# Score matmuls of the rope keys' low parts in 64 rows instead of 128

### What does this kernel compute?

```python
def apply_rope(x, cos, sin):
    x1, x2 = xf[..., :QK_ROPE_DIM // 2], xf[..., QK_ROPE_DIM // 2:]
    out = jnp.concatenate([x1 * cos - x2 * sin, x1 * sin + x2 * cos], axis=-1)
...
    s = (jnp.einsum('bqhd,bkhd->bhqk', qn, k_nope)      # 128 rows
         + jnp.einsum('bqhr,bkr->bhqk', qp, k_pe))      # 64 rows
    p = jax.nn.softmax(s.astype(jnp.float32) * scale, axis=-1).astype(v.dtype)
    return jnp.einsum('bhqk,bkhd->bqhd', p, v)
```

### Which lines change?

The eight matmuls of a block with `knh`, `knl` and `kph` stay at 128 rows. The two with `kpl` become two of 64 rows at the end of the block: the first half of the keys takes rows 0 to 63 with `qps`, the second half rows 64 to 127 with `qhi`. For that the order of the doubled columns changes so that each half of the rows holds a whole rope part: rows 0 to 63 of `qps` are the high part, rows 64 to 127 the low part, and `qhi` is the high part in all rows, kept for both query halves. The rotation then swaps groups of 32 rows instead of 64, in four operations instead of two. The sine table, the low-part column and the order of the weights follow.

```diff
--- before.py
+++ after.py
@@ -148,7 +148,7 @@
             ("cl", [P, CT, T], F32R), ("cq", [P, CT, T], F32), ("acc", [P, T], F32))
         _a, _b, knh, knl, rope, qhi = over(
             ("pad6", [P, 4, T], F32), ("pad7", [P, CT, T], F32), ("knh", [P, 2, T], F32R),
-            ("knl", [P, 2, T], F32R), ("rope", [P, 2, HT], F32), ("qhi", [P, HT], F32R))
+            ("knl", [P, 2, T], F32R), ("rope", [P, 2, HT], F32), ("qhi", [P, 2, HT], F32R))
         sb("region3", [P, 15 * T])
 
         psum = ctx.enter_context(nc.psum_tensor("psum", [P, 8, HT], F32))
@@ -904,10 +904,14 @@
                 for half in range(2):
                     t = slice(half * HT, half * HT + HT)
                     for m, (a, b) in enumerate(((qnh, knh[:, par]), (qnh, knl[:, par]), (qnl, knh[:, par]),
-                                                (qps, kph), (qps, kpl))):
-                        mm = pe.matmul(slot(n % 2)[:, t], a[:, g, q], b[:, t], start=m == 0, stop=m == 4)
+                                                (qps, kph))):
+                        mm = pe.matmul(slot(n % 2)[:, t], a[:, g, q], b[:, t], start=m == 0, stop=False)
                         if (half, m) == (0, 0) and (n == 3 or (n == 6 and par == 0)):
                             mm.then_inc(unit_done, 1)
+                for half, a in enumerate((qps, qhi)):
+
+                    t, rows = slice(half * HT, half * HT + HT), slice(ROPE * half, ROPE * half + ROPE)
+                    mm = pe.matmul(slot(n % 2)[:, t], a[rows, g, q], kpl[rows, t], start=False, stop=True)
                 mm.then_inc(s_done, 1)
 
             def turn(pair, par, n):
@@ -1349,7 +1353,7 @@
                 if kind[0] == "R":
                     g = int(kind[1])
                     act.wait_ge(qp_sum, pair * 4 + (2 * par + g + (3 if kind in AHEAD else 1)))
-                    act.activation(qhi[:, :], rope[:, 0, :], ACT.Copy).then_inc(qp_hi, 1)
+                    act.activation(qhi[:, g, :], rope[:, 0, :], ACT.Copy).then_inc(qp_hi, 1)
                     return
                 act.wait_ge(piece_done, number + 1)
                 half = int(kind[1])
@@ -1819,8 +1823,10 @@
             def rotate(src, cosv, sinv, out, tmp, parts, count, signal, mid):
 
                 dve.tensor_tensor(out, src, cosv, ALU.mult).then_inc(mid, 1)
-                dve.tensor_tensor(tmp[0:64, :], src[64:P, :], sinv[64:P, :], ALU.mult)
-                dve.tensor_tensor(tmp[64:P, :], src[0:64, :], sinv[0:64, :], ALU.mult).then_inc(parts, 1)
+                for r in range(4):
+                    to, of = (slice(32 * n, 32 * n + 32) for n in (r, r ^ 1))
+                    last = dve.tensor_tensor(tmp[to, :], src[of, :], sinv[of, :], ALU.mult)
+                last.then_inc(parts, 1)
                 dve.wait_ge(parts, count)
                 dve.tensor_tensor(out, out, tmp, ALU.add).then_inc(signal, 1)
 
@@ -1886,7 +1892,7 @@
 
                     dve.wait_ge(qp_hi, c)
                     dve.wait_ge(qp_sum, c)
-                    dve.scalar_tensor_tensor(qps[:, half, :], f32(qhi[:, :]), col[:, C_LOW:C_LOW + 1],
+                    dve.scalar_tensor_tensor(qps[:, half, :], f32(qhi[:, half, :]), col[:, C_LOW:C_LOW + 1],
                                              rope[:, 0, :], ALU.mult, ALU.add).then_inc(qp_lo, 1)
                     return
                 if kind[0] == "K":
@@ -2031,7 +2037,7 @@
         out += downs(g)
     w = inputs["l0_w_in_2"]
 
-    pe = np.concatenate([QR + KVR + r(a, a + ROPE // 2) for a in (0, 0, ROPE // 2, ROPE // 2)])
+    pe = np.concatenate([QR + KVR + r(a, a + ROPE // 2) for a in (0, ROPE // 2, 0, ROPE // 2)])
     out += [up(w, pe)]
     out += [up(w, r(P * n, P * n + P)) for n in range(CT)]
     g0 = QR + KVR + ROPE
@@ -2062,7 +2068,7 @@
     parts.append(np.stack([np.concatenate([b[CH * h:CH * h + CH] for b in (bf, bb)]) for h in range(HEADS)], 1))
     parts.append(inputs["conv_a"][0].reshape(3, 4, P).transpose(2, 1, 0).reshape(P, 12))
     parts.append(inputs["conv_ffn"][0].reshape(3, 2, FT, P).transpose(3, 2, 1, 0).reshape(P, 6 * FT))
-    parts.append(np.tile(np.repeat(np.array([0, -1], np.float32), 32), 2)[:, None])
+    parts.append(np.repeat(np.array([0, -1], np.float32), 64)[:, None])
     return np.ascontiguousarray(np.concatenate(parts, 1))
 
 
@@ -2082,7 +2088,7 @@
     same = i[:, None] // CH == i[None, :] // CH
     fwd, bwd = same & (i[:, None] <= i[None, :]), same & (i[:, None] >= i[None, :])
     masks = np.concatenate([fwd, bwd], 1).astype(np.float32)
-    return np.concatenate([c] * 4), np.concatenate([s, s, -s, -s]), np.eye(P, dtype=np.float32), masks
+    return np.concatenate([c] * 4), np.concatenate([s, -s, s, -s]), np.eye(P, dtype=np.float32), masks
 
 
 def kernel(**inputs):
```

### What did one profiled run look like?

One profiled execution on the slowest core, in us unless ns is written; L12 is line 12 of the kernel. 1 busy time (PEld: TensorE's weight loads), 2 busy tenths in 40 slices (PEclk: granted clock), 3 DMA queues, 4 the chain that ended last, 5 costly groups with the idle time before them and its releaser, 6 DMA issues.

```text
span 1874.5 us, 20822 instructions
## 1 busy us (share of the span) xinstructions
PE 1816.4 (97%) x8516; PEld 1488.6 (79%) x8516; DVE 1202.6 (64%) x1117; ACT 607.1 (32%) x750; POOL 716.9 (38%) x296
## 2 busy tenths in 40 slices
PE   6999999998999999999999999999999999999996
PEld 5778888886888888888888887777778888888784
DVE  6454677847797777777754566754466666666534
ACT  4233222254300000000123333411256656565621
POOL 5456555543135445445444345244421111201152
PEclk9999999998999999999999999999999999999998
DMA  4233222144322222222444355412311111102232
GB/s 165 103 111 102 79 79 79 45 147 135 113 90 68 79 67 67 73 83 68 137 156 151 118 174 174 157 37 76 103 38 34 35 45 34 33 23 68 85 124 90
DMA packets 58285, 170.81 MB, mean 91 GB/s; under 512 B 6592, under 2 KB 6976, under 8 KB 58208
## 3 DMA queue, kind: packets, MB, share of 16 engines
q1 hardware_dynamic: 41456, 122.18, 20.8%
q10 hardware_dynamic: 16752, 47.56, 6.7%
HBM read 131.44 MB, written 38.27 MB: 91 GB/s over the span
## 4 chain that ended last, share of the span: by engine, by line
PE 84%; DVE 7%; ACT 4%; issue 3%; DMA 1%; POOL 1%; ACTq 0%; DVEq 0%; SPq 0%
PE psum L550 40%; PE psum L810 9%; PE psum L908 6%; PE psum L574 5%; PE psum L929 5%; PE psum L866 4%; PE psum L965 4%; PE psum L731 3%; PE psum L918 3%; PE psum L891 1%; DVE ptl L1876 1%; ACT pth L1380 1%; PE psum L677 1%; DMA xr<-xT 1%; PE psum L590 1%
## 5 line engine op out<-in xcount | busy, mean ns | idle before, releaser
L461 POOL TENSOR_TENSOR wh<-wstage,ones 128x1024 fp32r<-128x1024 f32 x92 | 223.7, 2432 | 800.1 <-PE psum L550 379.4
L466 POOL TENSOR_TENSOR wl<-wstage,wh 128x1024 fp32r<-128x1024 f32 x134 | 348.5, 2603 | 199.5 <-ACT wh L1030 182.1
L550 PE MATMUL psum<-hh,wh 128*128 128x512 f32 x1184 | 372.0, 395 | 20.0 <-POOL wl L466 15.6
L550 PE MATMUL psum<-hl,wh 128*128 128x512 f32 x1184 | 366.1, 390 | 0.0
L550 PE MATMUL psum<-hh,wl 128*128 128x512 f32 x1184 | 365.5, 390 | 0.0
L550 PEld LDWEIGHTS psum<-hh,wh 128*128 128x128 f32 x1184 | 220.6, 188 | 72.5 <-issue 26.8
L550 PEld LDWEIGHTS psum<-hl,wh 128*128 128x128 f32 x1184 | 223.0, 188 | 46.9
L550 PEld LDWEIGHTS psum<-hh,wl 128*128 128x128 f32 x1184 | 222.9, 188 | 46.9
L1756 DVE SCALAR_TENSOR_TENSOR cc<-uu,col,cc 128x1023 f32<-128x1023 f32 x88 | 187.9, 2135 | 3.1
L1765 DVE TENSOR_TENSOR al<-ain,ah 128x512 fp32r<-128x512 f32 x44 | 103.0, 2351 | 87.3 <-ACT ah L1251 87.3
L1239 ACT ACTIVATE cc<-cc 128x1024 f32<-128x1024 f32 x22 | 23.3, 1061 | 374.2 <-DVE cc L1756 374.2
(11 more groups left out here) (275 smaller groups left out, 3324.6 us busy)
## 6 DMA issues: line engine op xcount, KB each, us to landing
wstage<-w_units SPq DMA_DIRECT2D x163, 512.0 KB, 3.6
acts<-cc ACTq DMA_DIRECT2D x22, 512.0 KB, 2.6
ain<-acts SPq DMA_DIRECT2D x44, 256.0 KB, 3.8
resid<-yo SPq DMA_DIRECT2D x32, 256.0 KB, 2.4
mix<-spill ACTq DMA_DIRECT2D x12, 512.0 KB, 2.6
xin<-xT ACTq DMA_DIRECT2D x8, 512.0 KB, 8.7
kq<-mix SPq DMA_DIRECT2D x16, 256.0 KB, 3.9
gates<-gspill ACTq DMA_DIRECT2D x8, 512.0 KB, 2.6
```

What stands on the lines that cost most here:

```text
L461: pool.tensor_tensor(high, wstage[:, u % STG], ones[:, :].unsqueeze(1).to_broadcast([P, 8, P]), ALU.mult).then_inc(w_high, 1)
L466: pool.tensor_tensor(low, wstage[:, u % STG], high.bitcast(F32), ALU.subtract).then_inc(w_split, 1)
L550: mm = pe.matmul(out[:, t], w[:, wslot, b, :], x[part][:, xk, t], start=start and n == 0, stop=stop and n == 2)
```

### What were the times without the change?

| | |
|---|---|
| time, median of 3 | 1877.07 us (1871.8 to 1877.71) |
| the profiled execution | 1876.34 us |
| its span | 1874.5 us |
| granted TensorE clock, mean | 0.993 |
| PE busy in the span | 1816.4 us (97%) |
| DVE busy in the span | 1202.6 us (64%) |
| ACT busy in the span | 607.1 us (32%) |
| line 908 (scores) in the chain that ended last | 6% |
| attention stage, first to last score matmul | 1362.5 to 1757.8 us |

### Did it help?

Slower: a run takes 0.87% more time than it did.

The kernel after the change took 1891.53 us (1890.8 to 1892.28) where the kernel before, run beside it, took 1875.5 us: ratio 1.0087, 95% interval 1.0069 to 1.0106. The spans of the two profiled executions differ as much, 1890.2 against 1874.5 us, so the traces can tell where the 16 us lie.

What follows compares the result with a forecast made beforehand. TensorE was taken to bound the attention stage. A loss of 0.05 us per block, about 3 us, was cut to 2 us for ScalarE-bound blocks, with the rotations nearly all absorbed: 1879 us, range 1865 to 1890 us.

Steps and rivals of the forecast that it cites:

- a visit to 64 rows: Attention score blocks on TensorE: a visit costs about 0.28 us besides its work, 0.05 us more per block, about 3 us.
- the longer rotations: VectorE: 1.38 us more per rotation, nearly all absorbed in its 19.4 us of waiting over 15 times for the weighing matmuls.
- Two 64-row matmuls on separate halves of the array run at once: End of each score block: the pair overlaps, a further pair costing 0.1125 us at 128 columns; 14.8 us could be saved.
- Blocks bound by the softmax: Attention blocks bound by ScalarE show neither sign, so about 3 us of loss was taken as 2 us.
- The strongest way to slower: Score blocks: pair not overlapped at 512 columns, whole 0.28 us in 64 blocks, 18 us, 1895 us; chance of slower 0.32.
- The way to faster: Score blocks: switches hide behind queued weight loads, most of 14.8 us comes back, 1865 us; chance of faster 0.25.

### Why was the prediction wrong?

The prediction was 1879 us, 1865 to 1890 as the range, with no change that counts as the likeliest. The kernel took 1891.53 us, 16 us more than the kernel before. **The loss has two causes of about equal size, and each is a step of the prediction that failed: a visit to 64 rows was priced too low, and the longer rotations were taken as absorbed everywhere.** With the rotation back in two operations the kernel took 1882.23 us, so the 64-row matmuls alone cost 9.8 us; with the matmuls back at full height it took 1884.09 us, so the longer rotations alone cost 11.7 us (both against the kernel before at 1872.43 us, on the chip of these runs). By the stretches of the traces they are 8.4 us (39.4 less 38.0 us from the first score matmul to the first weighing, 384.6 less 377.6 us from there to the last) and 10.2 us (141.3 less 134.1 us ahead of the scores, from the kernels with four and with two operations, and 41.0 less 38.0 us up to the first weighing).

The timed costs sum to 21.5 us and those of the traces to 18.6, where the whole change cost 16; the intervals of the two times reach down to 5.4 and 7.9 us. Part of the difference is seen in the traces. Well behind the keys' rotation TensorE waits 2.58 us for VectorE in the kernel before and in both kernels just named, but not in the trace of the whole change. In the kernel before the clock fell behind that wait, and the next 96 matmuls took 23.64 us, where the other two took 22.06. The change with its matmuls back at full height has the same instructions up to there as the whole change and does wait, so this is not the change's doing; what decides it is not shown.

- *Two 64-row matmuls on separate halves of the array run at once.* Right. They start 0.01 us apart, and a second pair added to each visit cost 0.24 us, the time of one full-height matmul.
- *A visit to 64 rows costs 0.28 us besides its work, so a block loses 0.05 us and the kernel 3 us.* This term was mis-sized: it measured 0.39 us with one pair and 0.40 us with two, so a block loses 0.16 to 0.18 us, and the kernel the 8.4 us read above. The estimate counted 0.09 us at the entry and 0.19 us up to the first matmul after the visit, and stopped there. The timeline of the kernel before, behind the eight pairs of 64 rows that the estimate used, shows the rest:

```profile
264.98 0.62 PE L550 MATMUL psum<-hl,wh 128*128 128x512 f32 x2
```

The two full-height matmuls right after those pairs started at 264.40 us, so they took 0.58 us from start to start where 0.46 is usual: 0.12 us of the switch lay in the matmul behind it. The Trainium skill, TensorEngine Tiling (Array Packing), section Tiling Modes, says that changing the tiling mode drains TensorE. The late starts on both sides of the visit agree with it, at about 0.2 us for each change of mode.

- *Blocks bound by the softmax don't show it.* Right: 4 of 16 blocks last as long with the change as without, 3.53 us the one shown. The prediction took a third off for them; a quarter is what the count gives.
- *The longer rotations disappear in VectorE's wait for the weighing matmuls.* Right where that wait exists: with the longer rotations and full-height matmuls a pair of heads takes 101.49 us, as before, while the wait shrinks from 19.4 to 2.6 us. Wrong for the whole kernel: three rotations have no weighing behind them. The keys' rotation and the first two of the first head lie on the path, and TensorE waits for them, 4.98 us instead of 1.42, 1.79 instead of 0.41 and 2.82 instead of 1.42. After the first and the last of these waits it runs at half its clock, for about 5 and 3 us, which costs about 2.3 us (192 matmuls take 46.05 us instead of 43.78) and 1.5 us more. An average over 15 later rotations said nothing about these.
- *The strongest way to slower, 1895 us, needed a pair that doesn't overlap.* It overlaps; that the time came near 1895 us is a coincidence. *The way to faster, 1865 us, needed switches hidden behind queued weight loads.* They are not hidden: the matmuls behind them start about 0.1 us late.

### What carries over to other kernels?

A pair of half-height matmuls replaces two full ones at the price of two switches. At 512 columns one pair per visit saved 0.23 us and cost 0.40; by these numbers, an estimate, two replaced pairs in a visit would about break even, and more would gain. So gather half-height work before switching. When a longer operation is to hide in a wait, look for the places where that wait is missing: the operations before the loop and its first pass pay in full, and pay again where the idle TensorE comes back at the lower clock.

### What did the runs show of the hardware?

A switch between 128 and 64 rows slows not only the next matmul but also the one behind it: from start to start it is 0.31, 0.43 and 0.34 us around the pair, where 0.23 us is the step at full height. VectorE's product of 32 rows by 512 columns takes as long as that of 64 rows, 687 ns against 684 to 694, so splitting by rows into twice as many operations doubled the time. The 1024-column products of the keys' rotation took 3.30 us while GpSimd was splitting weights and 1.22 us when it was not. After the change each of the three slowed VectorE operations ends 1.08 or 1.09 us after the GpSimd operation that was running when it began (1239.23 after 1238.15, 1242.56 after 1241.48, 1249.74 after 1248.65 us), as if it had first waited for it; this is read from the timelines and was not tested by itself. TensorE's granted clock was 0.50 after idle gaps of 4.98 and 2.82 us and 1.00 after gaps of 1.79 and 1.42 us. After the gap of 2.58 us it fell to 0.50 in the kernel before and stayed at 1.00 in two of the other kernels, and after one of 2.83 us it fell only 1.4 us into the work: one gap length can go either way.
